# Residual rows added inside the expert products, one expert's weights loaded early, and stabiliser rows broadcast by DMA

**Profile.** How to read it: one execution, slowest core, us unless ns; L and a number is a source line. 1 busy time by engine, 2 the same in 40 slices (tenths; PEclk the granted TensorE clock), 3 DMA queues, 4 the chain that set the end, 5 groups by cost and what they waited for, 6 DMA issues and landing times.

```text
span 1172.5 us, 14638 instructions
## 1 busy us (share of the span) xinstructions
PE 1037.9 (89%) x5606; PEld 681.4 (58%) x5606; DVE 496.7 (42%) x1269; ACT 292.2 (25%) x508; POOL 109.0 (9%) x161
## 2 busy tenths in 40 slices
PE   7999999998599789886899999999985997898873
PEld 6878888887244234333598987888872442243331
DVE  3862575556623112113746343426566332121128
ACT  3343223123112112113222333323321221121110
POOL 5000000000211111111000000000002111111110
PEclk9999999999799899989999999999997998899987
DMA  8345333277689999996522322221595999999944
GB/s 209 104 72 108 72 72 108 72 325 290 258 347 421 423 425 423 425 425 261 208 73 77 139 73 72 73 72 37 197 377 212 359 424 423 424 425 425 423 189 173
DMA packets 73158, 284.85 MB, mean 243 GB/s; under 512 B 10940, under 2 KB 27340, under 8 KB 47488
## 3 DMA queue, kind: packets, MB, share of 16 engines
q1 hardware_dynamic: 57520, 234.90, 53.0%
q10 hardware_dynamic: 4896, 31.46, 6.4%
q0 software_dynamic: 10672, 17.55, 4.3%
HBM read 280.72 MB, written 23.07 MB: 259 GB/s over the span
## 4 chain that ended last, share of the span: by engine, by line
PE 63%; DMA 15%; SPq 9%; DVE 7%; ACT 3%; issue 2%; ACTq 0%; POOL 0%; POOLq 0%; DVEq 0%
PE bank L2019 14%; PE bank L1691 14%; DMA wgu<-in_w_up 12%; PE bank L1894 11%; SPq L440 6%; PE bank L1917 4%; SPq L445 3%; PE bank L2054 2%; PE bank L1709 2%; PE bank L2087 2%; PE bank L1795 2%; DMA raw<-in_w_in_even 2%; PE bank L1619 1%; PE bank L1780 1%; PE bank L1883 1%
## 5 line engine op out<-in xcount | busy, mean ns | idle before, releaser
L1894 PE MATMUL bank<-wgu,xgt 128*64 128x512 f32 x1024 | 239.4, 621 | 46.6 <-DMA wgu<-in_w_up 43.1
L1894 PEld LDWEIGHTS bank<-wgu,xgt 128*64 128x64 f32 x1024 | 87.1, 143 | 194.3 <-issue 167.4
L984 DVE TENSOR_TENSOR wl<-raw,wh 128x2048 fp32r<-128x2048 f32 x37 | 84.8, 2291 | 131.6 <-ACT wh L684 131.6
L1917 PE MATMUL bank<-wd,htt 128*64 128x512 f32 x496 | 116.9, 597 | 16.9 <-issue 16.9
L1372 DVE TENSOR_TENSOR hh<-sg,bank 128x256 f32<-128x256 f32 x32 | 13.5, 421 | 253.4 <-ACT sg L839 253.4
L684 ACT ACTIVATE wh<-raw 128x2048 fp32r<-128x2048 f32 x37 | 70.8, 1913 | 152.5 <-PE bank L1691 98.2
L1917 PEld LDWEIGHTS bank<-wd,htt 128*64 128x64 f32 x496 | 39.9, 136 | 71.3 <-issue 71.3
L839 ACT ACTIVATE sg<-bank 128x256 f32<-128x256 f32 x32 | 12.3, 385 | 245.6 <-PE bank L1894 245.6
L1377 DVE COPY yt<-bank 128x512 f32<-128x512 f32 x32 | 22.1, 692 | 102.1 <-PE bank L1917 102.1
L2019 PE MATMUL bank<-xt_hi,wh 128*128 128x512 f32 x160 | 63.4, 396 | 0.6 <-DVE qg L1504 0.6
L2019 PE MATMUL bank<-xt_lo,wh 128*128 128x512 f32 x160 | 62.3, 389 | 0.0
(11 more groups left out here) (352 smaller groups left out, 1735.9 us busy)
## 6 DMA issues: line engine op xcount, KB each, us to landing
wgu<-in_w_gate SPq DMA_DIRECT2D x64, 1024.0 KB, 21.7
wgu<-in_w_up SPq DMA_DIRECT2D x64, 1024.0 KB, 25.3
wd<-in_w_down SPq DMA_DIRECT2D x36, 1024.0 KB, 24.9
wd<-in_w_down ACTq DMA_DIRECT2D x26, 1024.0 KB, 10.5
raw<-in_w_in_even SPq DMA_DIRECT2D x15, 1024.0 KB, 8.0
raw<-in_w_in_odd SPq DMA_DIRECT2D x28, 512.0 KB, 4.3
y<-y_rows SPq DMA_DIRECT2D x8, 1024.0 KB, 8.3
h<-in_x SPq DMA_DIRECT2D x8, 512.0 KB, 4.9
```

The costliest lines, as they stand in the source:

```text
L984: dve.tensor_tensor(wl[slot][:, :, :], raw_of(u, slot)[:, :, :], wh[slot][:, :, :], ALU.subtract)\
L1894: ins = pe.matmul(bank[2][B * b:B * (b + 1), :], xgt[:, k, B * b:B * (b + 1)], wgu[s][:, b, :, k, :], start=(k == 0), stop=(k == KT - 1))
L1917: ins = pe.matmul(bank[5 + n][B * b:B * (b + 1), :], htt[:, k, B * b:B * (b + 1)], w[:, n * 512:(n + 1) * 512], start=(k == 0), stop=(k == 1))
```

**Starting point.**

| | before |
|---|---|
| median of three runs (lowest to highest) | 1178.52 us (1176.66 to 1182.66) |
| profiled execution, its own time | 1174.26 us |
| its span on the core | 1172.5 us |
| PE, DVE, ACT, POOL busy | 1037.9, 496.7, 292.2, 109.0 us |
| chain of work that ended last | PE 63%, DMA 15%, SP queue 9%, DVE 7%, ACT 3% |
| PE idle ahead of `gate_up` (line 1894), whole span | 46.6 us, of which 43.1 us ended by the DMA of gate and up |
| PE idle ahead of `down` (line 1917) | 16.9 us |

**Task.**

```python
ALPHA = (2 * DEPTH) ** 0.25                      # DEPTH = 2
# even mixer, one chunk of an mLSTM head: d = exp(log_d - m_t[..., None])
for layer in range(DEPTH):
    mix = even_mixer(...) if layer % 2 == 0 else odd_mixer(...)
    h = layer_norm(ALPHA * h + mix, ln_g[layer, 0], ln_b[layer, 0])
    ffn = moe_ffn(h, router_w, router_bias, w_gate[layer], w_up[layer], w_down[layer])
    h = layer_norm(ALPHA * h + ffn, ln_g[layer, 1], ln_b[layer, 1])

# moe_ffn: two of 32 experts per row, gates gate / sum(gate), so they add up to 1
def expert_block(xb, e):                         # xb 128 x 1024, w_gate, w_up 1024 x 256, w_down 256 x 1024
    return (silu(xb @ w_gate[e]) * (xb @ w_up[e])) @ w_down[e]
```

**Modification.**

1. Stabiliser rows: GpSimd's queue stores the 4 x 512 rows to DRAM and reads them back to all 128 partitions. The four TensorE products and the four copies out of PSUM are gone.
2. Expert 6's gate and up (2 MB) are loaded into the zone of h, which is free once the normed rows are stored and turned. Pair 3 then loads only expert 7's gate and up into its slot.
3. Residual: h is no longer scaled in place. For each pair DVE computes ALPHA times the gathered rows with gain and bias (`residual_rows`, two operations on 128x1024), and TensorE adds them to the output of `down` with two products with the identity, each 128x512, between `hidden_t` and `down`. At the end the scaled h and its identity product fall away, and the first addition becomes a product with a scalar. A gather into a slot now waits for the residual rows made from it.

```diff
@@ -113,7 +113,9 @@
                 assert self.at <= self.end, name
                 return t
 
-        lnab = Zone(4 * KB, 8 * KB).take("lnab", [P, 2, D], f32)
+        spare = Zone(4 * KB, 12 * KB)
+        lnab = spare.take("lnab", [P, 2, D], f32)
+        xs = spare.take("xs", [P, D], f32)
         low = Zone(BASE - 4 * KB, KB)
         dst_hi = low.take("dst_hi", [P, 2, NT], f32)
         dst_lo = low.take("dst_lo", [P, 2, NT], f32)
@@ -162,6 +164,7 @@
         one = const.take("one", [P, 1], f32)
         warm = const.take("warm", [1, 1], f32)
         h = Zone(BASE + 18 * KB, 16 * KB).take("h", [P, NT, D], f32)
+        wgx = Zone(BASE + 18 * KB, 16 * KB).take("wgx", [P, 2, KT, F], f32)
         z = Zone(BASE + 18 * KB, 16 * KB)
         pt = [z.take(f"pt{i}", [P, 1280], f32) for i in range(2)]
         dd = [z.take("dd0", [P, 1280], f32), dd1]
...
@@ -421,15 +425,20 @@
 
             def load_ln(n):
                 if n == 1 or n == 3:
-                    sp.wait_ge(h_scaled, n // 2 + 1)
                     sp.wait_ge(dn_done[n // 2], 4)
                 if n == 2:
                     sp.wait_ge(ln_in, 2 * 32)
+                    sp.wait_ge(ga_diag, 1)
                 for i, w in enumerate((ln_g, ln_b)):
                     sp.dma_start((lngb if n % 2 else lnab)[:, i, :], w[n // 2, n % 2:n % 2 + 1, :].to_broadcast([P, D]))\
                       .then_inc(ln_in, 16)
 
-            def load_extra_down(l):
+            def load_extra(l):
+                sp.wait_ge(rows_out, 16 * NT * (l + 1))
+                sp.wait_ge(rt_ps, NT * (l + 1))
+                for i, w in enumerate((w_gate, w_up)):
+                    sp.dma_start(wgx[:, i, :, :].rearrange("p k f -> p (k f)"),
+                                 w[l][6:7].rearrange("a (p k) f -> p (a k f)", p=P)).then_inc(wgx_in[l], 16)
                 sp.wait_ge(xg_in[l][2], 16)
                 sp.dma_start(wdx[:, :, :].rearrange("p k n -> p (k n)"),
                              w_down[l][7:8].rearrange("a (p k) n -> p (a k n)", p=P)).then_inc(wdx_in[l], 16)
@@ -468,7 +477,10 @@
             def expert_weights(l):
                 for q in range(3, NFIX):
                     sp.wait_ge(gu_done[l], q - 2)
-                    load_gate_up(l, q % 3, (2 * q, 2 * q + 1))
+                    if q == 3:
+                        load_gate_up(l, 0, (7,), at=1)
+                    else:
+                        load_gate_up(l, q % 3, (2 * q, 2 * q + 1))
                 sp.wait_ge(blk_ready, l + 1)
                 iters = sp.value_load(ni[0:1, 0:1], min_val=1, max_val=3)
...
@@ -600,10 +612,16 @@
             pool.dma_start(gn[:, 1, :], ret_norm_g.to_broadcast([P, NH * HD])).then_inc(gn_in, 16)
 
 
+            pool.wait_ge(rows_ready, 1)
+            pool.dma_start(m_dram[:, :], mrow[:, :]).then_inc(m_out, 16)
+            pool.wait_ge(m_out, 16)
+            pool.dma_start(mb[:, :, :].rearrange("p h t -> p (h t)"),
+                           m_dram.rearrange("h t -> (h t)").rearrange("(a n) -> a n", a=1).to_broadcast([P, NH * T]))\
+                .then_inc(mb_sb, 16)
             for n in range(NH):
 
                 if n == 0:
-                    pool.wait_ge(mb_sb, 2)
+                    pool.wait_ge(mb_sb, 16)
                     pool.wait_ge(consts, 1)
                 else:
                     pool.wait_ge(d_ready, n)
@@ -632,7 +650,7 @@
                 for q in range(3):
                     gather(q, tok[:, q:q + 1])
                 for q in range(NFIX):
-                    pool.wait_ge(xg_tr[l], q + 1)
+                    pool.wait_ge(xs_ready[l], q + 1)
                     gather(q % 3, tok[:, q + 3:q + 4])
                     pool.wait_ge(ya_ready[l], q + 1)
                     pool.wait_ge(yd_ready[l], q + 1)
...
@@ -748,13 +766,9 @@
             link(act.activation(ex[:, :], zf[:, :], ACT.Exp))
             act.activation(ex[:, :], ex[:, :], ACT.Ln, bias=one[0:4, 0:1]).then_inc(gate_ln, 1)
             split_unit(4, 0)
-            act.wait_ge(mb_ps, 1)
-            for i in range(2):
-                ins = act.activation(mb[:, i, :], bank[4 + i][:, :], ACT.Copy)
-            ins.then_inc(mb_sb, 1)
             split_unit(5, 1)
             silu_heads(1)
-            act.wait_ge(mb_sb, 2)
+            act.wait_ge(mb_sb, 16)
             act.wait_ge(uc_sb, 1)
             act.activation(en[:, :, :], uc[:, :, 32:32 + NH], ACT.Exp).then_inc(en_sb, 1)
             decays(0)
@@ -1148,10 +1162,6 @@
             split_unit(4, 0)
             convolve(1, 0)
             convolve(1, 1)
-            dve.wait_ge(mb_ps, 1)
-            for i in (2, 3):
-                ins = dve.tensor_copy(mb[:, i, :], bank[4 + i][:, :])
-            ins.then_inc(mb_sb, 1)
             convolve(1, 2)
             convolve(1, 3)
             split_unit(5, 1)
@@ -1376,20 +1386,22 @@
                 def keep_y(par):
                     dve.tensor_copy(yt[par][:, 512:D], bank[6][:, :]).then_inc(yd_ready[l], 1)
 
+                def residual_rows(q, s):
+                    dve.scalar_tensor_tensor(xs[:, :], xg[s][:, :], ALPHA, lnab[:, 0, :], ALU.mult, ALU.mult)\
+                       .then_inc(xs_scaled[l], 1)
+                    dve.wait_ge(xs_scaled[l], q + 1)
+                    dve.scalar_tensor_tensor(xs[:, :], lnab[:, 1, :], ALPHA, xs[:, :], ALU.mult, ALU.add)\
+                       .then_inc(xs_ready[l], 1)
+
+                dve.wait_ge(ln_in, 32 * (2 * l + 1))
                 keep_rows(0)
+                residual_rows(0, 0)
                 for q in range(NFIX):
                     pair(q, q == 0)
                     if q >= 2:
                         dve.wait_ge(y_out[l][q % 2], 16 * (q // 2))
                     keep_y(q % 2)
-                    if 1 <= q <= NT:
-                        t = q - 1
-                        dve.wait_ge(rows_out, 16 * NT * (l + 1))
-                        dve.wait_ge(ln_in, 32 * (2 * l + 1))
-                        link(dve.scalar_tensor_tensor(h[:, t, :], h[:, t, :], ALPHA, lnab[:, 0, :], ALU.mult, ALU.mult))
-                        ins = dve.scalar_tensor_tensor(h[:, t, :], lnab[:, 1, :], ALPHA, h[:, t, :], ALU.mult, ALU.add)
-                        if q == NT:
-                            ins.then_inc(h_scaled, 1)
+                    residual_rows(q + 1, (q + 1) % 3)
                 iters = dve.value_load(ni[0:1, 0:1], min_val=1, max_val=3)
                 with dve.Fori(0, iters) as it:
                     for j in range(TRIP):
@@ -1397,6 +1409,7 @@
                         pair(TRIP * it + (NFIX + j), False)
                         dve.wait_ge(y_out[l][par], (TRIP // 2 * 16) * it + 16 * ((NFIX + j) // 2))
                         keep_y(par)
+                        residual_rows(TRIP * it + (NFIX + j + 1), (NFIX + j + 1) % 3)
 
             def gate_diagonals():
...
@@ -1407,8 +1420,8 @@
             def add_left(t, l=0):
                 hs = h[:, t, 0:C]
                 dve.wait_ge(y2_in[t], 16 * (l + 1))
-                for c in range(2):
-                    link(dve.scalar_tensor_tensor(hs, y2[t][:, c * D:c * D + C], ga[:, c, t:t + 1], hs, ALU.mult, ALU.add))
+                link(dve.tensor_scalar(hs, y2[t][:, 0:C], ga[:, 0, t:t + 1], None, ALU.mult))
+                link(dve.scalar_tensor_tensor(hs, y2[t][:, D:D + C], ga[:, 1, t:t + 1], hs, ALU.mult, ALU.add))
                 tile_stats(t, 0)
                 dve.wait_ge(right_ready, NT * l + t + 1)
                 return dve.bn_stats(stat[:, 2 * t + 1, :], bank[4 + t][:, :])
...
@@ -1647,14 +1658,8 @@
                                         stop=(k == KT - 1 and n == 2))
                 ins.then_inc(gate_tr, 1)
 
-            def m_rows():
+            def u_cols():
                 pe.wait_ge(rows_ready, 1)
-                for i in range(NH):
-                    ins = pe.matmul(bank[4 + i][:, :], sel4[0:4, i, :], mrow[0:4, :], start=True, stop=True)
-                ins.then_inc(mb_ps, 1)
-
-            def u_cols():
-                pe.wait_ge(mb_sb, 2)
                 for t in range(NT):
                     ins = pe.transpose(bank[4][:, 64 * t:64 * t + 64], rows[:, t * P:(t + 1) * P], ident[0:64, 0:64])
                 ins.then_inc(uc_ps, 1)
...
@@ -1884,15 +1888,16 @@
                                            ident[:, :])
                     ins.then_inc(xg_tr[l], 1)
 
-                def gate_up(q, s, first):
+                def gate_up(q, s, first, extra=False):
                     pe.wait_ge(xgt_a[l], q + 1)
                     pe.wait_ge(xgt_d[l], q + 1)
                     if not first:
                         pe.wait_ge(hh_ready[l], q)
                     for k in range(KT):
                         for b in range(2):
+                            w = wgx[:, :, k, :] if extra and not b else wgu[s][:, b, :, k, :]
                             ins = pe.matmul(bank[2][B * b:B * (b + 1), :], xgt[:, k, B * b:B * (b + 1)],
```

(53 more changed lines are left out.)

**After the run.** New time over old: 0.9955, so close to no change.

The changed kernel took 1172.45 us in the median (1168.84 to 1175.69, 20 runs) against 1177.72 us (1173.67 to 1182.76, 20 runs) of the kernel before. The ratio is 0.9955, with a 95% interval of 0.9942 to 0.9969: 5.3 us less, 3.7 to 6.8 us.

What follows compares the result with a forecast made beforehand. It took TensorE to bound the even mixer and weight transfers the experts. Even mixer -5, experts +1 and tails -2.4 summed to -6.4 us of 1178.5, giving 1172 us, range 1162 to 1179.

Steps and rivals of the forecast that it cites:

- -5 us to the even mixer: Even mixer, bound by TensorE: removing the four selecting products and the slow products behind them saves 5 us.
- +1 us to the experts: Expert stages, both layers: the last pair pays +1.2 us, early weights return 0.7; +0.5 per layer.
- -2.4 us to the tails behind them: Tail of each layer: right half's identity product goes, 0.87 us, cheaper first addition gives 0.3; both layers -2.4 us.
- 3.7 and 1.5 us: Even mixer: 3.7 us for four selecting products, an estimated 1.5 for about ten slow ones at 0.63 instead of 0.39.
- the 40 us of the prediction: Even mixer: the DMA broadcast of the stabiliser rows has some 40 us until it is needed.
- 1.74 us a pair: Experts: two identity products at 0.87 us each per pair, of which 0.52 us fills the wait ahead of down.
- only the last pair pays: Experts: a pair's TensorE work grows to 13.7 us, under its 14.8 us weight transfer; only the last pair costs +1.2 us.
- 0.7 a layer: Experts: early 2 MB would save 4.9 us of transfer, but almost all goes idle awaiting pair 1's gate_up; -0.7 us counted.
- the prediction had 1.4 us: Everything beside the stabiliser rows: experts +1 us in both layers and tails -2.4 us in both layers.

**Why the prediction was right where it was, and which step missed.**

The prediction was 1172 us in a range of 1162 to 1179; 1172.45 us was measured. It had given -5 us to the even mixer, +1 us to the experts and -2.4 us to the tails behind them. The sum was 6.4 us less than before, and 5.3 us less (3.7 to 6.8) was measured. That the two times agree within half a microsecond is luck in part: the prediction started from 1178.5 us, and the 20 runs of the kernel before gave 1177.7.

**The main cause is the store and broadcast of the stabiliser rows by DMA.** Made alone in the kernel before, it took 1173.55 us, 0.9962 of before (0.9945 to 0.9979), which is 4.5 us (2.5 to 6.5) of the 5.3. With it undone in the changed kernel, the four products in its place, the time rose by 2.5 us (1174.97 us). So it is half of the gain or more, but its size stays between 2.5 and 6.5 us. In the trace the even mixer ends 5.4 us earlier: 3.6 us are the four selecting products on the critical engine, 1.8 us the projection's products behind them, which the chip ran at a granted clock of 0.56 before and of 1.00 after. The prediction had 3.7 and 1.5 us. Ten products 0.24 us longer, its own figures, would have been 2.4 us; products overlap, and the slow ones started 0.43 us apart in place of 0.23. TensorE never waits for the DMA way, as predicted: the store was issued at 56.1 us, the broadcast at 58.1, and it had landed 5.3 us later. But the slack was not the 40 us of the prediction. ScalarE's first operation that reads the rows started at 75.4 us, 12 us after the landing, and GpSimd's at 63.5, after a wait of 4.8 us for the broadcast; that one is off the critical chain and still began 2.9 us earlier than before (66.4). The Trainium skill's page TensorE: Matmul & The Clock Gate, section What's actually happening, says that the engine's clock is gated between a slow and a fast level by how busy the engine has lately been. This trace agrees that the clock follows what the engine did just before: it was 0.56 behind the four small products and 1.00 without them. TensorE had no idle time there, so in this place no wait lowered it.

**The identity products are hidden.** The step was: 1.74 us a pair, 0.52 us of it in the wait ahead of `down`, the pair's 13.7 us still below the transfer of its weights, so that only the last pair pays. The trace shows 1.72 us, a pair of 13.6 us, and no wait ahead of `down` any more. Left out, the products gave back 4.5 to 5.5 us of their 55 us. That is more than the last pairs' 2.4 us: without them `gate_up` of pair 1 also ends 1.1 us earlier and frees its slot for pair 4, which the prediction had counted with the early weights. The wait for gate and up was 43.1 us before, 16.2 us with the products and 37.2 us without them. TensorE is busy for 221.7 of 229.6 us in the experts of layer 0, and still it is the weights that set the length of the stage.

**The early 2 MB are lost for the most part, as predicted.** Pair 3 then loads only 3 MB, and pair 4's weights may be issued only when `gate_up` of pair 1 has freed its slot, 13.6 us after that of pair 0. In that stretch the DMA engines ran at 271 GB/s, and at 363 GB/s with the early load undone. Undone, the kernel took 1175.72 us, 3.2 us more by medians, and its experts took 0.2 to 1.1 us more a layer once the last product group's slow clock is taken out, by which of three profiles with the same expert stages they are compared with; I had predicted 0.7 a layer. The kernel's 3.2 us are not sharp: the ratios to before were 0.9982 (0.9964 to 1.0001) without the early weights and 0.9955 (0.9942 to 0.9969) with them. The same 2 MB left out in pair 9, where the DMA engines are full, took 10.2 to 11.5 us off the kernel, and 5.0 and 4.9 us off the two expert stages. So a byte is worth little or its full transfer time, by whether the engines have another transfer to go on with.

**The step that failed is the term of the tails, -2.4 us.** It was 0.87 us of identity product and 0.3 us of a cheaper first addition in each layer. In layer 0 the stretch from the last `down` to the odd mixer's products went from 54.0 to 53.9 us: 0.1 us in place of 1.2. The removed product became a wait for the experts' outputs, as the timelines of TensorE show (start, us, and in brackets the wait ahead and what ended it). The kernel before, the second to the third of the four groups, with the identity product of line 1961 in between:

```profile
562.33 1.88 PE L1959 MATMUL bank<-y,dga 128*128 128x512 f32 x4
564.04 1.02 PE L1961 MATMUL bank<-h,ident 128*128 128x512 f32 x2
565.37 1.98 PE L1959 MATMUL bank<-y,dga 128*128 128x512 f32 x4 [0.31 <-DMA y<-y_rows]
```

The changed kernel, all four groups:

```profile
555.10 1.95 PE L1971 MATMUL bank<-y,dga 128*128 128x512 f32 x4 [1.07 <-DMA y<-y_rows]
557.48 1.98 PE L1971 MATMUL bank<-y,dga 128*128 128x512 f32 x4 [0.42 <-DMA y<-y_rows]
561.35 1.99 PE L1971 MATMUL bank<-y,dga 128*128 128x512 f32 x4 [1.89 <-DMA y<-y_rows]
563.83 1.98 PE L1971 MATMUL bank<-y,dga 128*128 128x512 f32 x4 [0.50 <-DMA y<-y_rows]
```

Before, the third of these groups had waited 0.31 us and the others not at all, because 2.8 us of products a tile took as long as a tile's transfer. I had read the chain, in which the identity product stood, as if what TensorE needs next had already landed. With the odd mixer's weights held back until the outputs had landed, the waits were still 3.1 us.

One pair of executions does not fix the size. Over all profiled executions the stretch was 54.0 and 55.6 us with the old tail (scaled residual and identity product) and 53.2 to 54.1 us with the new one. Split at the end of the right halves (the four groups above), it shows where the term went wrong. From the last `down` to there it was 21.1 us in both kernels with the identity product, and in the six without it 21.3, 20.9, 20.9, 20.8, 20.7 and 19.5 us: in five of the six 0.4 us at most came of the 0.87. From there to the odd mixer's products it was 32.9 us before and 32.5 us after: here the 0.3 us of the cheaper first addition are found. Four more kernels with the new tail took 32.5 or 32.6 us too. The last one, with the identity products of the experts left out, took 34.7 us, and the old tail with the stabiliser rows as the only change 34.5 us; both had a stretch of products at a granted clock of 0.65 and 0.55, and the 55.6 us come from that.

In layer 1 the whole step appears behind the last transfer of outputs on the chain: before, the end came 22.8 us after it had landed (1149.73), and now 21.6 us after (1147.75). But there the last scatter took 4.12 us and not 3.07, and the whole tail came out 0.4 us longer in this execution. The other kernels with the new residual had scatters of 3.18, 3.76, 3.97, 4.12 and 4.12 us and tails of 37.8 to 39.0 us, the shortest with the shortest scatter; the two with the old one had 3.07 and 3.10 us, and tails of 38.8 and 39.1. So the longer scatter goes with the new residual in five of six executions and takes back most of the step; why it is longer is open.

The experts' +1 us was about right: 229.6 us and 232.2 us against 229.5 and 230.1 (two other kernels with the new stages took 229.5 and 230.4 us in layer 0, 230.4 and 230.9 in layer 1). Of the 2.1 us in layer 1, 1.7 us are the slow clock of the last `gate_up`. Together with the 7 to 9 us by which executions of one kernel differ, it can account for this pair of profiles showing 3.1 us and the medians 5.3 us.

What stays open is the split to the microsecond. All that the change does beside the stabiliser rows measured 0.9978 of before (0.9960 to 0.9997), 0.4 to 4.7 us less; the prediction had 1.4 us.

**What to carry to other kernels.**

Where transfers bind, ask of each byte moved earlier what the engines do in the time that it leaves: if the next transfer waits for a buffer to be freed, the time stays idle, and 2 MB are worth 0.2 to 1.6 us (1.6 is half of the kernel's 3.2) and not 4.9. Work added to an engine that waits for those transfers is nearly free, even at 97% busy (4.5 to 5.5 us of 55 here), and small products with few rows on an engine that binds can cost more than their own time (3.6 us and another 1.8 here). A product on the critical chain is worth its duration only if what it waits for next has long landed.

**What the runs showed of the hardware.**

TensorE's granted clock behind equal waits for weights is not always the same, and at one place that lands in the time. The two windows are those of a wait of 3.8 us with the `gate_up` behind it (first two rows), and of the last `gate_up` of layer 1 (third), in the changed kernel:

```profile
423.90:427.90 4.00, 0.17 (x4) 0.02 (x2) 3.05 (x3) 0.60 (x1) 1.13 (x1) 0.81 1.01 420
427.90:437.60 9.70, 9.70 (x33) 2.83 (x33) 0.00 (x0) 0.00 (x0) 1.01 (x1) 0.72 1.03 426
1114.61:1123.39 8.78, 8.78 (x33) 3.19 (x33) 1.13 (x1) 0.00 (x0) 2.19 (x4) 0.81 0.38 150
```

The first costs nothing, since the transfers are behind. The other followed a wait of only 2.1 us and costs 1.7 us of the kernel, because no transfer follows that could hide it. The same group after a wait of 2.04 us in layer 0 took 7.09 us at 1.00, and after 2.04 us in layer 0 of the kernel without the early weights it took 8.78 us. Executions of one kernel differ by 7 to 9 us, and this is 0 to 3.4 us of it.

Adding work shortened the work beside it: `gate_up` took 609 ns an instruction with the identity products and 629 ns without them, as the waits for weights were fewer and shorter (8 of 16.2 us in all against 15 of 37.2) and fewer groups behind them ran slow (three against seven).
